# Two heads' matmuls, issued alternately or one head after the other, in gated linear attention and retention

**Trace summary.** One profiled execution on the slowest core, in us unless ns is written; L12 is line 12 of the kernel. 1 busy time (PEld: TensorE's weight loads), 2 busy tenths in 40 slices (PEclk: granted clock), 3 DMA queues, 4 the chain that ended last, 5 costly groups with the idle time before them and its releaser, 6 DMA issues.

```text
span 3250.0 us, 36971 instructions
## 1 busy us (share of the span) xinstructions
PE 3036.6 (93%) x13794; PEld 2376.3 (73%) x13794; DVE 2142.5 (66%) x2425; ACT 1639.7 (50%) x1933; POOL 262.2 (8%) x234
## 2 busy tenths in 40 slices
PE   7988989999999999999979968999998987999998
PEld 3855567777777777777757746888887765888887
DVE  4556459999999999999966444443456457443445
ACT  2342338778887878778853222332335237332334
POOL 1054710000000000000010000000000000000000
PEclk8999969999999999999988978999999988999999
DMA  6245749999999999999963212333232210323220
GB/s 215 70 133 171 249 160 364 376 375 375 373 365 375 376 376 365 370 376 376 367 199 133 85 51 75 95 91 104 88 107 78 81 57 1 87 90 103 91 65 27
DMA packets 225085, 643.10 MB, mean 198 GB/s; under 512 B 20054, under 2 KB 38516, under 8 KB 224036
## 3 DMA queue, kind: packets, MB, share of 16 engines
q1 hardware_dynamic: 207984, 577.70, 49.6%
q0 software_dynamic: 12816, 51.39, 5.6%
q10 hardware_dynamic: 4100, 11.59, 1.0%
HBM read 608.10 MB, written 32.51 MB: 197 GB/s over the span
## 4 chain that ended last, share of the span: by engine, by line
PE 82%; DVE 11%; ACT 3%; issue 2%; DMA 1%; DVEq 0%; ACTq 0%; SPq 0%; POOLq 0%
PE ps L272 79%; PE ps L288 3%; DVE arena L192 2%; DVE arena L203 2%; ACT wunits L463 2%; DVE ring_r L471 1%; DVE arena L199 1%; ACT arena L237 1%; DVE arena L211 1%; DMA arena<-in_ctx 1%; DVE arena L215 1%; DVE arena_r L471 1%; DVE arena_r L203 0%; DVE H L192 0%; DMA sum_scratch<-arena 0%
## 5 line engine op out<-in xcount | busy, mean ns | idle before, releaser
L471 DVE TENSOR_TENSOR ring_r<-ring,wunits 128x1024 fp32r<-128x1024 f32 x795 | 949.9, 1220 | 659.9 <-ACT wunits L463 635.3
L463 ACT ACTIVATE wunits<-ring 128x1024 fp32r<-128x1024 f32 x795 | 834.6, 1054 | 810.0 <-PE ps L272 797.6
L272 PE MATMUL ps<-arena_r,wunits 128*128 128x512 f32 (+1 forms) x3552 | 1112.7, 395 | 15.9 <-DVE arena_r L192 6.9
L272 PE MATMUL ps<-wunits,arena_r 128*128 128x512 f32 x3520 | 991.1, 399 | 6.7 <-DVE arena_r L192 6.7
L272 PEld LDWEIGHTS ps<-arena_r,wunits 128*128 128x128 f32 x3552 | 672.0, 191 | 165.9 <-issue 16.6
L272 PEld LDWEIGHTS ps<-wunits,arena_r 128*128 128x128 f32 x3520 | 658.5, 189 | 152.0 <-DVE arena_r L192 8.5
L272 PE MATMUL ps<-arena_r,ring_r 128*128 128x512 f32 (+1 forms) x1776 | 695.9, 392 | 0.0
L272 PE MATMUL ps<-ring_r,arena_r 128*128 128x512 f32 x1280 | 410.3, 391 | 0.0
L272 PEld LDWEIGHTS ps<-arena_r,ring_r 128*128 128x128 f32 x1776 | 337.8, 190 | 70.7
L471 DVE TENSOR_TENSOR arena_r<-arena,wunits 128x1024 fp32r<-128x1024 f32 x240 | 284.9, 1222 | 16.5 <-ACT wunits L463 9.4
L463 ACT ACTIVATE wunits<-arena 128x1024 fp32r<-128x1024 f32 x240 | 254.3, 1061 | 65.5 <-PE ps L272 63.5
(11 more groups left out here) (171 smaller groups left out, 1909.0 us busy)
## 6 DMA issues: line engine op xcount, KB each, us to landing
ring<-in_w_gu SPq DMA_DIRECT2D x382, 512.0 KB, 8.0
ring<-in_w_down SPq DMA_DIRECT2D x170, 512.0 KB, 6.6
arena<-in_w_gu SPq DMA_DIRECT2D x146, 512.0 KB, 8.3
arena<-in_w_down SPq DMA_DIRECT2D x94, 512.0 KB, 6.2
ring<-in_w_ada SPq DMA_DIRECT2D x48, 512.0 KB, 4.7
ring<-in_ffn_w_gate SPq DMA_DIRECT2D x44, 512.0 KB, 3.7
ring<-in_ffn_w_up SPq DMA_DIRECT2D x44, 512.0 KB, 3.6
ring<-in_ffn_w_down SPq DMA_DIRECT2D x40, 512.0 KB, 3.7
```

Of the source, the lines that this page charges most:

```text
L272: ins = self.e.matmul(o, l_, r_, start=start, stop=stop, skip_group_check=True)
L463: q.inc(q.e.activation(h, raw, ACT.Copy), (st.tag, "hi", i))
L471: q.inc(q.e.tensor_tensor(lo, raw, h.bitcast(F32), ALU.subtract), (st.tag, "lo", i))
```

**Old kernel.**

| | before |
|---|---|
| median of 3 runs | 3251.21 us (3250.18 to 3252.18) |
| profiled execution, its time / its span | 3252.18 us / 3250.0 us |
| TensorE matmul busy | 3036.6 us (93%) |
| VectorE busy | 2142.5 us (66%) |
| ScalarE busy | 1639.7 us (50%) |
| granted TensorE clock, mean | 0.955 |
| chain that ended last | PE 82%, DVE 11%, ACT 3%, issue 2%, DMA 1% |

**Reference program.**

```
# GLA, per head and direction
a = einsum('bhntk,bhnsk->bhnts', qc * exp(bcum - b_mid), kc * exp(b_mid - bcum)); a = where(mask, a, 0)
o = einsum('bhnts,bhnsv->bhntv', a, vc) + einsum('bhntk,bhnkv->bhntv', qc * exp(bcum), s_prev)
# retention, 8 heads of width 64, chunks of 128 tokens
scores = einsum('bhncd,bhnsd->bhncs', qf, kf) * intra_decay
intra  = einsum('bhncs,bhnse->bhnce', scores, vf)
inter  = einsum('bhncd,nbhde->bhnce', qf * q_decay, r_prev)
ret    = head_layer_norm(intra + inter)
```

**Change tried.** In GLA's scores and in its products with the states, the loop over the two heads becomes the outer one: all matmuls of head 0, then all of head 1. In retention the same is done for the scores, the products with the values and the products with the states, and moreover the whole turn is split by head on TensorE: scores, one step, values and states of head 0, two steps, then the same for head 1. There were two steps after the scores of both heads and four at the end. VectorE takes three steps after the mask of each head instead of six after both. The number and the shapes of the matmuls stay as they are.

```diff
@@ gla_pe
-                sb_ = [p.bank(("scores", ci, hl)) for hl in range(2)]
-                for j in range(4):
-                    js = slice(j * 128, (j + 1) * 128)
-                    for hl in range(2):
-                        if j == 0:
-                            p.claim(("scores", ci, hl))
-                        ps = slice(hl * 64, hl * 64 + 64)
-                        p.mm(PB[sb_[hl]][:, js], KM[ps, js], QM[ps, js], j == 0, j == 3,
+                for hl in range(2):
+                    b = p.bank(("scores", ci, hl))
+                    p.claim(("scores", ci, hl))
+                    ps = slice(hl * 64, hl * 64 + 64)
+                    for j in range(4):
+                        js = slice(j * 128, (j + 1) * 128)
+                        p.mm(PB[b][:, js], KM[ps, js], QM[ps, js], j == 0, j == 3,
                              ("scores", ci, hl) if j == 3 else None)
...
-                for n in range(8):
-                    ns = slice(n * 64, (n + 1) * 64)
-                    for hl in range(2):
-                        ps = slice(hl * 64, hl * 64 + 64)
+                for hl in range(2):
+                    ps = slice(hl * 64, hl * 64 + 64)
+                    for n in range(8):
+                        ns = slice(n * 64, (n + 1) * 64)
                         p.mm(PB[OB[hl]][:, ns], ST[ps, n, hl * 128:(hl + 1) * 128], QBs[ci % 2][ps, ns], False,
@@ heads_pe
-            halves = [(hl, slice(hl * 64, hl * 64 + 64)) for hl in range(2)]
-            sc = [p.bank(("rsc", pr, hl)) for hl in range(2)]
-            for ch in range(4):
-                cs = slice(ch * 128, (ch + 1) * 128)
-                for hl, ps in halves:
-                    if ch == 0:
-                        p.claim(("rsc", pr, hl))
-                    p.mm(PB[sc[hl]][:, cs], K3[ps, pr, cs], Q3[ps, pr, cs], ch == 0, ch == 3,
-                         ("rsc", pr, hl) if ch == 3 else None)
-            p.step()
-            p.step()
-            p.claim(("ret", pr))
-            for ch in range(4):
-                cs = slice(ch * 128, (ch + 1) * 128)
-                for hl, ps in halves:
-                    h = 2 * pr + hl
-                    p.wait_ge(*dve("rsc", pr, hl))
+            for hl in range(2):
+                h = 2 * pr + hl
+                ps = slice(hl * 64, hl * 64 + 64)
+                name = ("rsc", pr, hl)
+                b = p.bank(name)
+                p.claim(name)
+                for ch in range(4):
+                    cs = slice(ch * 128, (ch + 1) * 128)
+                    p.mm(PB[b][:, cs], K3[ps, pr, cs], Q3[ps, pr, cs], ch == 0, ch == 3, name if ch == 3 else None)
+                p.step()
+                p.wait_ge(*dve("rsc", pr, hl))
+                if hl == 0:
+                    p.claim(("ret", pr))
+                for ch in range(4):
+                    cs = slice(ch * 128, (ch + 1) * 128)
                     p.mm(PB[ob][ps, cs], V3[:, ch, h * 64:(h + 1) * 64], SMs[hl][:, cs], ch == 0, False)
-            p.wait_ge(*dve("states"))
-            for ch in range(1, 4):
-                cs = slice(ch * 128, (ch + 1) * 128)
-                for hl, ps in halves:
+                p.wait_ge(*dve("states"))
+                for ch in range(1, 4):
+                    cs = slice(ch * 128, (ch + 1) * 128)
                     p.mm(PB[ob][ps, cs], RS[ps, ch - 1, pr, hl * 64:hl * 64 + 64], QD[ps, pr, cs], False, ch == 3,
                          ("ret", pr, hl) if ch == 3 else None)
-            for _ in range(4):
+                p.step()
                 p.step()
@@ heads_dve
                 v.free(("rsc", pr, hl))
-            for _ in range(6):
+                v.step()
+                v.step()
                 v.step()
```

**Forecast.** TensorE was taken to bound GLA, and VectorE's chain retention from the second pair on. GLA's 7.2 us less 1.5 us for a wait gave 5.7, plus 2.3 in retention, 8 us: predicted 3258.5 us, range 3251 to 3267.

**Outcome.** The kernel now needs 0.54% more time.

| | before | after |
|---|---|---|
| median of 4 executions | 3251.48 us (3250.18 to 3252.18) | 3269.47 us (3266.44 to 3274.62) |
| span of the traced execution | 3250.0 us | 3265.2 us |
| TensorE matmul busy | 3036.6 us | 3061.1 us |
| VectorE busy | 2142.5 us | 2139.1 us |

The ratio is 1.0054, with a 95% interval of 1.0040 to 1.0068: the kernel is 18.0 us slower by the medians and 17.6 us by the ratio (13.0 to 22.1), and the forecast range ended at 3267 us. The two traced executions differ by 15.2 us, so the traces show about 3 us less than the medians do. VectorE's busy time stayed within 0.2%. TensorE is busy for 24.5 us longer with the same matmuls.

A forecast was written before the change was run, and what follows sets the result against it.

The forecast's parts named there:

- the lost overlap: GLA and retention: matmuls on the two partition halves stop overlapping; 7.2 us in GLA, about 2.6 us of TensorE time in retention.
- retention's term: Retention stage: +0.5, +1.3, +1.0 and -0.5 us for the four pairs, +2.3 us in all.
- The last line: The prediction's closing figures: 3258.5 us, range 3251 to 3267; slower by over 0.2% given 0.55.
- the price of a state record: GLA state products: 89 ns per record on one half, against 62 ns alternated; 32 x 27 ns = 0.86 us, four times.
- the price of a score record: GLA scores: 130 ns per record, against 72 ns alternated; 16 x 58 ns = 0.93 us, four times.
- a constant clock: GLA and retention: added time counted from fixed prices per record, with no term for a change of clock.
- the loss absorbed by a later wait: GLA stage: the later 3.04 us wait for a weight transfer absorbs 1.5 us, leaving +5.7 us.
- the reading that TensorE goes on at once except in one gap: GLA stage: TensorE's only long gap is 5.5 us, so added time passes to the end, except what a later wait absorbs.
- The reading of the chain: Retention from pair two: VectorE's chain sets the path, 14.4 us copy to copy; mean starts earlier, second mask follows the variance.
- The other side: The strongest way to the opposite outcome, in GLA and retention: the time falls to 3247 us; no separate chance given.
- The rival: Halves overlap little now; retention's mask and mean start up to 1.8 us earlier in three pairs: 3247 us, no separate chance.

**Why the prediction was wrong in size and right in direction.**

The main cause of the 18.0 us is the lost overlap between the matmuls of the two heads, which use different halves of TensorE's rows, of its output, or of both. Issued alternately, GLA's matmuls on partitions 0 to 63 and on 64 to 127 ran at 62 ns (64 columns) and 72 ns (128 columns) a record, of which a matmul in fp32 has two; on one half they follow at 106 and 107 ns. In retention the products with the values stand on all rows and differ in the half of the output that they write; they lost the overlap too (14 weight loads in 0.85 us before, 8 after). With GLA's two loops changed alone the kernel took 8.5 us more (5.5 to 11.7), with the order inside retention's three groups alone 8.1 us more (4.9 to 11.1), and with all of retention's change 8.1 us more (5.2 to 11.4). 8.5 + 8.1 = 16.6 us, where the whole change has 17.6 us by the same measure (13.0 to 22.1), so the two stages account for the whole within the noise. The Trainium skill, TensorE: Matmul & The Clock Gate, section "The mechanism", says that matmuls on different tiles of the array overlap. The trace agrees: two alternated state records start 7 ns apart, and on one half 112 ns apart.

**Right: the direction and the lost overlap.** The prediction said that the halves would stop overlapping and that TensorE's path in GLA would carry the loss to the end. It did: the expert stage behind it kept its length (1522.60 and 1522.38 us), and so passed the delay on.

**Where the forecast of 8 us fell short.** In GLA the forecast was 7.2 us of longer records less 1.5 us for a wait, 5.7 us. The GLA stretch grew by 10.15 us in the trace. TensorE was busy 14.0 us longer there: the dearer records at full clock make 4 x (0.55 + 1.39) = 7.8 us of it, which leaves 6.3 us that an estimate by these numbers puts down to the lower clock; 3.9 us of idle time went the other way. In retention the forecast was 2.3 us, and the stage grew by 5.47 us. So two terms failed: the clock, which the prediction put at nothing without a reason, and retention's term, which was less than half of what was measured. The last line was also not quite its own sum: 3251.2 + 8 is 3259.2 us, and it said 3258.5.

**Wrong: the price of a state record.** The prediction took 89 ns for 64 columns on one half from a group of 8 transposes (0.71 us), and so 4 x 0.86 = 3.4 us. A matmul record measured 106 ns, which gives 4 x 1.39 = 5.6 us at full clock. A transpose is not the same kind of record: 8 weight loads of transposes took 0.57 us, and 32 of state records 3.25 us, which is 71 and 102 ns each, with the same 64 rows and 128 columns. The price does not come from the moving columns: with each product cut to 32 of its 64 columns the records still took 104 ns. The weight load sets it: in a group with 128 weight columns the second load started 108 ns after the first. An estimate from the Trainium skill, TensorE: Matmul & The Clock Gate, section "LDWEIGHTS (loading the stationary operand)", where a load takes its columns divided by 1.2 in ns, is 107 ns for 128 columns and 53 ns for 64. The matmuls' loads agree, at 108 and 55 ns from the first start to the second; those of the transposes, also of 128 columns, started 60 ns apart and do not. The same page's section "The mechanism" says that a load overlaps matmuls in flight only where the row group differs. The measurement decides otherwise here: load after stream on the same half would make 64 moving columns dearer than 32, and they cost 106 and 104 ns. What one half lacks is the second load beside its own.

**Wrong: the price of a score record, the other way.** The prediction took 130 ns from full-height records and expected 0.93 us a turn; it was 107 ns and 0.55 us, 2.2 us in four turns instead of 3.7. Together with the state records that makes 7.8 us where 7.2 was forecast: two wrong prices nearly cancelled, which was luck.

**Wrong: a constant clock.** The prediction priced every record at full clock. In the GLA stretch the mean granted clock was 0.94 in the three traces with GLA's order as before, and 0.88 or 0.89 in the five with any part of it changed; the time at its lower level grew from 13.6 to 30.7 us. The state records alone grew by 9.4 us (19.05 us from 9.68), not 5.6, and 16 unchanged records behind one group went from 2.05 to 3.78 us. What in the change brings the clock down is not shown: TensorE was busy for a larger part of the stretch, not a smaller one (93% against 90%). That the change does it at all rests on eight traces, one for each kernel, whose clocks already differed ahead of GLA (below).

**Wrong: the loss absorbed by a later wait.** The prediction took off 1.5 us for a wait of 3.04 us for a weight transfer. That wait was 3.18 us after: it moved along with TensorE. Other gaps did absorb: TensorE's idle time in the stretch fell from 12.1 to 8.3 us, among them the wait for VectorE from 5.55 to 4.64 us. So the reading that TensorE goes on at once except in one gap was too strong: less than half of its idle time lay in that gap.

**Wrong in size: retention.** Forecast were +0.5, +1.3, +1.0 and -0.5 us for the four pairs of heads, +2.3 us in all. Held against the trace of the kernel before, whose clock was close in the first two pairs (0.94 against 0.97), those took 28.60 instead of 25.19 us: +3.4, not +1.8. The third pair took 17.12 instead of 15.08 us: +2.0, not +1.0, and +2.8 to +3.0 against the four other kernels whose retention was untouched (14.16 to 14.28 us). The fourth took 14.45 instead of 14.43 us: nothing, where 0.5 us was to be won, and 0.5 us more than in those four. The sum is +5.47 us. Which term of the loss was too small in the first pairs is not shown. The reading of the chain was right: in the last pair the centring began 2.86 instead of 4.86 us after the copy, and the second mask put ahead of the variance took it all back (8.16 against 8.20 us). With the split left out and only the order changed the stage was as long (73.33 us against 72.77), so no cost or gain of the split is seen in sum.

**The other side.** The rival, that little overlap was there to lose and that mask and mean would start up to 1.8 us earlier in each of three pairs, fell: 32 alternated state records took 2.00 us and 3.39 us head by head, and in the last pair the centring did come 2.0 us earlier but none of it reached the next copy.

**What stays open.** Retention's change costs 8.1 us (5.2 to 11.4), but its stage is only 5.2 to 6.0 us longer in the three traces that have it or its order alone. The rest of a trace differs by up to 5.8 us between kernels with the same instructions there (from the large copy to the output store 1307.18 to 1313.02 us), and a traced execution need not be a typical one: that of the order alone was the fastest of ten, 5.9 us below their median. And 8 unchanged records ahead of GLA took about 6.3 us in the five traces with GLA changed and 5.4 us in the other three. Nothing changed before them; the clock's course there depends on something that these runs don't show. So how much of GLA's 6.3 us at the lower clock is the change's own stays open.

**What to carry to other kernels.**

Matmuls of two heads that use different halves of the rows, or write different halves of the output, were faster issued alternately; the inner loop over heads is what did that here. To price the loss of it, take a matmul record of the same kind, and not a transpose: at full clock a record on one half with 128 weight columns cost 104 to 107 ns, whether it streamed 32, 64 or 128 columns, and one with 64 weight columns that streamed 128 came every 109 ns. Then look at the granted clock of the stage in both traces: unchanged matmuls pay for a low stretch too (2.05 us became 3.78), and two such changes in one stage need not add up (5.9 and 9.2 us alone, 10.2 us together).

**What was not expected of the hardware.**

- Weight loads of 128 columns paced fp32 records on one half: 3.33 us for 32 records of 32 columns, 3.39 us for 64 columns. Their loads took 102 ns each in the group, and those of transposes of the same shape 71 ns.
- Records on all 128 rows with 64 weight columns each overlapped as well when they alternated between the two halves of the output: 14 loads in 0.85 us, against 8 head by head.
- The granted clock of a 116 us stage went from 0.94 to 0.88 although TensorE was busy for a larger part of it (90% before, 93% after).
- The scores alone, 2.2 us of added records at full clock, made the stage 5.9 us longer in their one trace.
